# The last half block of attention values in two matmul passes, and a reordered epilogue, in a hybrid decoder layer

## The edit

The 64 unused columns of the last key block in `hTa_hi` are filled with the low part of that block's 64 keys (their twins), once, in `last_twins`. One 128-column matmul with the high weights then gives high x high in rows 0 to 63 and low x high in rows 64 to 127, and a second matmul with 64 stationary columns adds high x low to rows 0 to 63: two matmuls for that block in place of three. The factor of the values is repeated for the twin rows (`twin_inv`), and the probabilities of the 64 keys are written twice by one more exponential for each head, in place of the zeros. In the epilogue the squares read the section's bank and write to another (4 to 7), without waiting for the copy; the copies wait for the squares; the last copy stands behind the mean; and the four stores go through two queues.

```diff
@@ -41,6 +41,7 @@
 ODD = NEAR // 2
 KEYS = HALF + ODD
 KB = KEYS // P + 1
+TWIN = KEYS - (KB - 1) * P
 NBLK = SEQ // P
 TOK_A = 6 * P
 DH = 64
@@ -216,7 +217,7 @@
 MK_BANK, MV_BANK = 6, 7
 DK_BANK = {f"dk{g}": 0 if g else 2 for g in range(N_DIL // 2)}
 G_BANK = 3
-O_BANKS = (2, 3, 0, 1)
+O_BANKS, O_SCRAP = (2, 3, 0, 1), (4, 5, 6, 7)
 WB = 4
 DV_BANKS = {"dv0": (0, 1, 6), "dv1": (0, 1, 2), "dv2": (0, 1, 2)}
 LB, TB, OB = 4, 6, 7
@@ -433,7 +434,7 @@
         ssx2 = small[:, 50:60]
         amax, aden, arden = (small[:, 60 + 2 * i:62 + 2 * i] for i in range(3))
         least = ssx2[:, 0:4].rearrange("p (a b) -> p a b", b=2)
-        yst, inv2 = small[:, 66:70], small[:, 70:78]
+        yst, inv2, twin_inv = small[:, 66:70], small[:, 70:78], small[:, 79:80]
         ps = ctx.enter_context(nc.psum_tensor("ps", [P, 8, 512], F32))
         logs = ps[:, 6:8, :].rearrange("p a c -> p (a c)")
 
@@ -470,7 +471,7 @@
         at_hi_done, at_lo_done, gate_w_in, hi_pool, gated = sems("at_hi_done", "at_lo_done", "gate_w_in", "hi_pool", "gated")
         at_hi_early, at_lo_early, half_least = sems("at_hi_early", "at_lo_early", "half_least")
         tab_landed = sems("tab_landed0", "tab_landed1")
-        tab_ready, sc_set, carried = sems("tab_ready", "sc_set", "carried")
+        tab_ready, twins_set, twin_exp, carried = sems("tab_ready", "twins_set", "twin_exp", "carried")
 
         m_turned, m_hi, m_lo, y_copied, y_sq, y_sum, y_var, y_root, y_inv, y_out, out_stored = sems(
             "m_turned", "m_hi", "m_lo", "y_copied", "y_sq", "y_sum", "y_var", "y_root", "y_inv", "y_out", "out_stored")
@@ -625,6 +626,9 @@
                 if u == RAW2_FROM:
                     for c in range(4):
                         sp.dma_start(xres[c], x[0:P, c * 512:(c + 1) * 512]).then_inc(post_in, 16)
+            for c in (1, 3):
+                sp.wait_ge(y_out, c + 1)
+                sp.dma_start(out[:, c * 512:(c + 1) * 512], y[c]).then_inc(out_stored, 16)
 
         @block.gpsimd
         def _(pool):
@@ -803,7 +807,7 @@
                     for i, bank in enumerate(DV_BANKS[name]):
                         for b in (2 * i, 2 * i + 1):
                             last = act.activation(vhl[:, b, 4 * j:4 * j + 4, 0:DH], ps[:, bank, b % 2 * 256:(b % 2 + 1) * 256].rearrange("p (h c) -> p h c", c=DH),
-                                                  ACT.Copy, scale=inv[:, 2 + b:3 + b])
+                                                  ACT.Copy, scale=inv[:, 2 + b:3 + b] if b < KB - 1 else twin_inv)
                         if i < 2:
                             last.then_inc(v_hi, 1)
                 elif kind == "dk":
@@ -822,8 +826,7 @@
                     act.preload_act_table_set("natural_log_exp_and_others")
                 elif kind == "o":
 
-                    act.wait_ge(y_copied, j + 1)
-                    last = act.activation(ps[:, O_BANKS[j], :], ps[:, O_BANKS[j], :], ACT.Square, accum_out=ssx[:, j:j + 1])
+                    last = act.activation(ps[:, O_SCRAP[j], :], ps[:, O_BANKS[j], :], ACT.Square, accum_out=ssx[:, j:j + 1])
                 last.then_inc(evac_act, 1)
 
             def keys_in(h):
@@ -931,8 +934,17 @@
                         act.wait_ge(negmax_done, n + 1)
                         w = KEYS if kind == "dil" else MEM
                         src = sc[:, hd, 0:w] if kind == "dil" else ps[:, LB + hd, 0:MEM]
+                        if kind == "dil":
+
+                            act.activation(sc[:, hd, KEYS:KB * P], sc[:, hd, KEYS - TWIN:KEYS], ACT.Exp, bias=amax[:, hd:hd + 1], scale=-1.0).then_inc(twin_exp, 1)
+                            act.wait_ge(twin_exp, n - N_MEM + 1)
                         act.activation(sc[:, hd, 0:w], src, ACT.Exp, bias=amax[:, hd:hd + 1], scale=-1.0,
                                        accum_out=aden[:, hd:hd + 1]).then_inc(exps, 1)
+
+            def last_twins():
+
+                act.wait_ge(unit_used, END["dk0"])
+                act.activation(hTa_hi[:, :, KEYS:TOK_A], r32(hTa_lo[:, :, KEYS - TWIN:KEYS]), ACT.Copy).then_inc(twins_set, 1)
 
             def mix_hi(r):
 
@@ -969,6 +981,8 @@
                     keys_in(1)
                     copy_low_rank()
                 name, i = sect(u)
+                if u == FIRST["m3"]:
+                    last_twins()
                 for k, _ in steps(u):
                     for h, stage in GLA_AT.get((u, k), ()):
                         gla(h, stage)
@@ -1000,7 +1014,7 @@
             evac("o3")
             act.wait_ge(y_var, 1)
             act.activation(yst[:, 1:2], yst[:, 0:1], ACT.Sqrt).then_inc(y_root, 1)
-            for c in range(4):
+            for c in (0, 2):
                 act.wait_ge(y_out, c + 1)
                 act.dma_start(out[:, c * 512:(c + 1) * 512], y[c]).then_inc(out_stored, 16)
             act.wait_ge(out_stored, 64)
@@ -1104,6 +1118,8 @@
                 c = slice(2, ROWS)
                 inverse_root(var[:, c], root_[:, c], tmp[:, c], inv[:, c], x_inv, 0)
                 diagonals(diag[:, :], NBLK, 2)
+                for r in range(0, P, TWIN):
+                    dve.tensor_copy(twin_inv[r:r + TWIN, :], inv[0:TWIN, KB + 1:KB + 2])
                 dve.tensor_tensor(inv2[:, :], inv[:, c], inv[:, c], ALU.mult).then_inc(x_inv, 1)
 
             def low_rank():
@@ -1158,7 +1174,7 @@
                         for b in (2 * i, 2 * i + 1):
                             v = vhl[:, b, 4 * j:4 * j + 4, :]
                             last = dve.scalar_tensor_tensor(v[:, :, DH:2 * DH], ps[:, bank, b % 2 * 256:(b % 2 + 1) * 256].rearrange("p (h c) -> p h c", c=DH),
-                                                            inv[:, 2 + b:3 + b], r32(v[:, :, 0:DH]), ALU.mult, ALU.subtract)
+                                                            inv[:, 2 + b:3 + b] if b < KB - 1 else twin_inv, r32(v[:, :, 0:DH]), ALU.mult, ALU.subtract)
                         if i < 2:
                             last.then_inc(v_lo, 1)
                 elif kind == "dk":
@@ -1175,6 +1191,7 @@
                     if j == 0:
                         dve.wait_ge(post_in, 128)
                     k8 = "p (k c) -> p k c"
+                    dve.wait_ge(evac_act, SEC_NO[name] + 1)
                     dve.tensor_tensor(y[j].rearrange(k8, k=KT // 2), ps[:, O_BANKS[j], :].rearrange(k8, k=KT // 2), wpost[j], ALU.mult).then_inc(y_copied, 1)
                     return
                 last.then_inc(evac_dve, 1)
@@ -1317,7 +1334,6 @@
                     half = LOGITS_BY_HALF.index(k)
                     c = slice(half * (KEYS // 2), (half + 1) * (KEYS // 2))
                     if half == 0:
-                        carry(sc_set, 1)
                         carry(tab_ready, 2 * g + 2)
                     carry(logits, 2 * a + half + 1)
                     for hd in range(2):
@@ -1384,10 +1400,6 @@
                         scores_lo(0, NBLK, True)
                     if name == "dv0" and k == NORM_AT:
                         gla_norm()
-                    if name == "dv2" and k == 0:
-
-                        dve.wait_ge(g_mixed, 1)
-                        dve.memset(sc[:, :, KEYS:KB * P], 0.0).then_inc(sc_set, 1)
                     if att_step(u, k):
                         attention(*att_step(u, k))
                 if (name, i) in O_COPIES:
@@ -1398,14 +1410,15 @@
                     gate_mix(GATE_AT[u])
                 if u in MIX_TURNS:
                     mix_lo(MIX_TURNS[u])
-            evac("o3")
 
             dve.wait_ge(evac_act, SEC_NO["o3"] + 1)
             dve.tensor_reduce(yst[:, 0:1], ssx[:, 0:4], AXX, ALU.add).then_inc(y_sum, 1)
             dve.wait_ge(y_sum, 1)
             dve.tensor_scalar(yst[:, 0:1], yst[:, 0:1], 1.0 / D, EPS, ALU.mult, ALU.add).then_inc(y_var, 1)
+            evac("o3")
             dve.wait_ge(y_root, 1)
             inverse_root(yst[:, 0:1], yst[:, 1:2], yst[:, 2:3], yst[:, 3:4], y_inv, 0)
+            dve.wait_ge(y_copied, 4)
             for c in range(4):
                 dve.scalar_tensor_tensor(y[c], y[c], yst[:, 3:4], xres[c], ALU.mult, ALU.add).then_inc(y_out, 1)
 
@@ -1492,10 +1505,16 @@
                             pe.wait_ge(evac_act, SEC_NO[f"dv{j - 1}"] + 1)
                             pe.wait_ge(evac_dve, SEC_NO[f"dv{j - 1}"] + 1)
 
+                        if b == KB - 1:
+
+                            pe.wait_ge(twins_set, 1)
+                            if not final:
+                                pe.matmul(out_, thi, whi, start=False, stop=False)
+                            mm = pe.matmul(out_[0:TWIN], thi[:, 0:TWIN], wlo, start=False, stop=False)
+                            return pe.matmul(out_, thi, whi, start=False, stop=True) if final else mm
                         pe.matmul(out_, thi, whi, start=first and b % 2 == 0, stop=False)
                         pe.matmul(out_, thi, wlo, start=False, stop=False)
-                        mm = pe.matmul(out_, tlo, whi, start=False, stop=final and b % 2 == 1)
-                    return mm
```

(1 more changed line is left out.)

## The computation

```python
h = rmsnorm(x, norm_pre_w)
dq, dk, dv, gq, gk, gv, g_lr, mq, gate = split(h @ w_in)       # x: (1024, 2048)
a = dilated_attention(dq * 64**-0.5, dk, dv, rel_bias)          # 12 heads of 64
o_gla = gla_attention(...)                                      # 4 heads, 128 keys / 256 values wide
o_mem = memory_attention(...)                                   # 4 heads into 256 memory tokens
mix = concatenate([a, o_gla, o_mem])
y = (mix * silu(gate)) @ w_out                                  # (1024, 2048)
return x + rmsnorm(y, norm_post_w)
```

## The kernel as it stood

| what | us |
|---|---|
| timed, median of 3 (lowest, highest) | 662.23 (660.0, 662.23) |
| the profiled execution, device time | 659.11 |
| its span on the core shown | 657.2 |
| TensorE busy (span 656.6 on the page's core) | 633.2 (96%) |
| GpSimd, ScalarE, VectorE busy | 390.0, 356.9, 286.8 |
| TensorE's share of the chain that ended last | 83% |

### Profiler output for the unedited kernel

One profiled execution on the slowest core, in us unless ns is written; L12 is line 12 of the kernel. 1 busy time (PEld: TensorE's weight loads), 2 busy tenths in 40 slices (PEclk: granted clock), 3 DMA queues, 4 the chain that ended last, 5 costly groups with the idle time before them and its releaser, 6 DMA issues.

```text
span 656.6 us, 10636 instructions; the slowest of 8 cores (655.6 to 657.2 us)
## 1 busy us (share of the span) xinstructions
PE 633.2 (96%) x3902; PEld 561.6 (86%) x3902; DVE 286.8 (44%) x516; ACT 356.9 (54%) x678; POOL 390.0 (59%) x332
## 2 busy tenths in 40 slices
PE   6999999999989999999999999999999999999893
PEld 6888988888978888888899989999979999999672
DVE  3898545545693222222302322221334443443796
ACT  5898355755963445444544645455374443443763
POOL 2343427637656656556466667575696775776682
PEclk8999999999999999999999999999999999999998
DMA  8999533543464777776766767664857533556882
GB/s 220 290 245 251 145 98 98 163 138 98 130 168 129 198 201 193 206 184 198 199 171 171 206 170 194 173 166 142 219 140 174 162 117 91 170 155 195 228 237 64
DMA packets 65878, 113.18 MB, mean 172 GB/s; under 512 B 12087, under 2 KB 18423, under 8 KB 65828
## 3 DMA queue, kind: packets, MB, share of 16 engines
q1 hardware_dynamic: 62704, 106.10, 59.2%
q0 software_dynamic: 2000, 4.79, 3.0%
q10 hardware_dynamic: 1124, 1.63, 1.0%
HBM read 111.39 MB, written 6.99 MB: 180 GB/s over the span
## 4 chain that ended last, share of the span: by engine, by line
PE 83%; DVE 7%; ACT 4%; DMA 3%; issue 2%; POOL 1%; ACTq 0%; DVEq 0%
PE ps L1547 29%; PE ps L1495 5%; PE ps L1497 4%; PE ps L1475 4%; PE ps L1496 4%; PE ps L1478 4%; PE ps L1481 4%; PE ps L1451 4%; PE ps L1449 4%; PE ps L1450 4%; DMA w_raw<-in_w_units 2%; PE ps L1610 2%; ACT w_hi L720 2%; PE ps L1686 1%; PE ps L1677 1%
## 5 line engine op out<-in xcount | busy, mean ns | idle before, releaser
L643 POOL TENSOR_TENSOR w_lo<-w_raw,w_hi 128x512 fp32r<-128x512 f32 x236 | 312.7, 1345 | 192.2 <-ACT w_hi L720 190.6
L720 ACT ACTIVATE w_hi<-w_raw 128x512 fp32r<-128x512 f32 (+1 forms) x314 | 188.4, 623 | 158.3 <-PE ps L1497 44.1
L1547 PE MATMUL ps<-hTa_hi,w_hi 128*128 128x352 f32 (+1 forms) x352 | 92.9, 345 | 4.8 <-ACT hTb_hi L729 3.9
L1037 DVE TENSOR_TENSOR w_lo<-w_raw,w_hi 128x512 fp32r<-128x512 f32 x62 | 57.1, 925 | 78.4 <-ACT w_hi L720 78.1
L1547 PE MATMUL ps<-hTa_lo,w_hi 128*128 128x352 f32 (+1 forms) x352 | 88.1, 332 | 0.2 <-DVE hTb_lo L1049 0.2
L1495 PE MATMUL ps<-w_hi,hTa_hi 128*128 128x256 f32 x288 | 81.6, 283 | 0.7 <-POOL w_lo L643 0.5
L1497 PE MATMUL ps<-w_hi,hTa_lo 128*128 128x256 f32 x288 | 80.2, 279 | 0.0
L1496 PE MATMUL ps<-w_lo,hTa_hi 128*128 128x256 f32 x288 | 80.2, 278 | 0.0
L1547 PE MATMUL ps<-hTa_hi,w_lo 128*128 128x352 f32 (+1 forms) x320 | 79.5, 330 | 0.0
L1547 PEld LDWEIGHTS ps<-hTa_hi,w_hi 128*128 128x128 f32 x352 | 57.7, 189 | 11.7 <-ACT hTb_hi L729 4.3
L1547 PEld LDWEIGHTS ps<-hTa_lo,w_hi 128*128 128x128 f32 x352 | 58.2, 189 | 0.4 <-DVE hTb_lo L1049 0.4
(11 more groups left out here) (255 smaller groups left out, 1210.3 us busy)
## 6 DMA issues: line engine op xcount, KB each, us to landing
w_raw<-in_w_units SPq DMA_DIRECT2D x274, 256.0 KB, 4.1
w_raw<-in_x_units SPq DMA_DIRECT2D x32, 256.0 KB, 4.0
xta<-in_x_t SPq DMA_DIRECT2D x15, 384.0 KB, 5.7
bias_tables<-bias_rows SPq DMA_DIRECT2D x24, 160.0 KB, 4.1
over_v<-in_w_units SPq DMA_DIRECT2D x14, 256.0 KB, 4.7
w_raw<-in_w_units SPq DMA_DIRECT2D x16, 192.0 KB, 5.3
tab<-bias_tables POOLq DMA_DIRECT2D x12, 256.0 KB, 3.4
xtb<-in_x_t SPq DMA_DIRECT2D x16, 128.0 KB, 6.1
```

What stands on the lines that cost most here:

```text
L643: pool.tensor_tensor(low(u), raw(u), r32(w_hi[:, u % PARTS, :]), ALU.subtract).then_inc(lo_pool, 1)
L720: act.activation(dst[:, 0:n], src[:, 0:n], ACT.Copy).then_inc(hi_done, 1)
L1547: mm = pe.matmul(out_, wt, (thi, tlo)[part], start=first and n == 0 and opens, stop=final and n == len(passes) - 1 and closes)
```

## A guess before measuring

TensorE was taken to bound the shortened stage. 5.4 us from matmuls plus 0.8 from the epilogue minus 0.3 for added ScalarE work gave 5.9 us off about 661.3: 655.4 us, range 652.0 to 658.8.

## Timing with the edit

The edit hardly moved the run time (-0.4%).

The changed kernel takes 659.15 us (median of 7 runs, 657.62 to 660.91) against 662.23 us before on the same chip; the ratio is 0.996, interval 0.9946 to 0.9973. By the medians that is 3.1 us and by the ratio 2.6 us, about half of the 5.9 us forecast.

The account below looks back on a forecast made before the run.

Parts of the forecast that it names:

- 48 matmuls off a full TensorE: Value sections: each of 16 steps in three sections loses one of 18 matmuls, 5.4 us, all on the path.
- The price of 0.113 us: Value sections: a 256-column matmul starts every 0.113 us, read from 35 steps between 401.11 and 405.07 us.
- The drain of a partial tile: 64-column matmuls: a partial stationary tile drains TensorE, some 0.35 us each; 48 would add 17 us, ending at 672 us.
- Twelve small exponentials hidden behind TensorE's other work: Heads' chains on half idle ScalarE: each lengthened by some tenths of a us, hidden; 0.3 us left for copy and exponentials.
- The epilogue: After the last matmul: early squares start the mean 1.1 us sooner, about 0.7 us left; second store queue at most 0.2.

## Afterwards

### Why the prediction missed: the saving came, and half of it was given back

I forecast 655.4 us (652.0 to 658.8) with 85% for a gain over 0.5%; the changed kernel took 659.15 us, ratio 0.996 (0.9946 to 0.9973), and on another chip, with an edit that left the order of its instructions as it was, 0.9983 (0.9969 to 0.9997). The main cause is the extra exponential of 64 probabilities, put ahead of the large one in the chain that TensorE's transposes wait for: it cost 2.3 us in five pairs of heads, where I had left 0.3 us for all six. Put alone into the kernel before, it made the time 0.69% longer (665.04 us against 660.91), and this includes the wait of the fourth point below.

- **48 matmuls off a full TensorE, 5.4 us.** Right in kind, too large in size: the value sections went from 152.1 to 147.6 us, 4.5 us. The matmul with 64 stationary columns starts at the usual step, 0.12 us. The price of 0.113 us was not the fault: it came from a short stretch, and over the three sections a step was 0.119 us, so 48 of them are 5.7 us. Of that 1.2 us came back in steps that are somewhat longer now: that of the first matmul of a block is 0.124 us on average, before 0.121, and that from a 512-column matmul of another section into a block of values 0.281, before 0.263. Why they are longer was not tested.
- **The drain of a partial tile, named as the strongest way to the other side.** It did not come: no step beside the 64-column matmul is longer. It was argued from tiles with 64 rows, and those are another case.
- **Twelve small exponentials hidden behind TensorE's other work, 0.3 us left for them.** This step failed. I went by ScalarE's busy share and did not follow a chain. In the kernel before TensorE reached the transposes just as the exponential was done, 1.03 us after its start, so there was no slack at all: with 0.38 us put in front, TensorE's step ahead of the transposes went from 0.25 to 0.63 us, and a pair's period grew by 0.47 us, 2.3 us in five periods (127.5 to 129.9). With the 64 probabilities copied behind the large exponential, in front of the last two transposes only, the five periods were back at 127.5 us. The sixth pair falls into the stretch behind the last keys and has its part in the 1.5 us that this stretch grew.
- **No term for anything else.** The sum assumed that nothing else moves, and this failed too. Behind the last keys TensorE waited 1.96 us for weights and not 0.90, because VectorE's product for the gate started behind a subtraction of GpSimd and not ahead of it (1.37 us and not 0.28). On three cores of the profile the clock then stood at 1.2 GHz and not 2.4 for 3.4 us, 1.5 us more for each of them, and the time is the slowest core's. It is no cost of the changed work: one idle instruction of ScalarE in the kernel before brought the same wait on all eight cores and 0.25% more time, and leaving the extra exponential out of the changed kernel did not remove it. With the idle instruction the stretch from the last pair's queries to TensorE's end grew by 0.7 us on cores that kept the clock, with the extra exponential in place by 1.5.
- **The epilogue, 0.8 us in the sum, 0.7 of it from the squares and 0.1 from the stores.** Right in kind. On every core of the profile the parts are the same: sum of the squares 1.2 us sooner behind the last matmul, the last copy gives 0.3 back, and the last final operation ends 1.0 us sooner behind it. The second queue gave nothing (4.0 us to the end, as before). The changed epilogue alone in the kernel before measured 1.002 (0.9994 to 1.0047), which does not show a gain of 1 us in the time and does not tell it from none.

The sum by stages is -4.5 + 2.3 + 1.5 - 1.2 + 0.3 = -1.6 us, each a median of the cores; the median core's whole span fell by 1.1 us (656.2 to 655.1), as some cores lose more in the pairs. The timed medians gave 3.1 us less on one chip, and the ratio on another is worth 1.1 us. What stays open is how often the clock falls after the 1.96 us wait: on none, two, three, four, five or seven cores of eight in the six profiles that show it. Open too is what a kernel without the wait would take: moving the product for the gate behind the low part of the weights was not tried.

### What to carry to other kernels

A small instruction on a half idle engine is free only if the chain that it joins has slack where the bound engine waits last; find the transposes or matmuls that start right when their input is done, and put added work behind them. When a saving moves little, lay the stages of all cores side by side: here one table showed the saving and two places that gave half of it back. Differences of a quarter of a per cent can come from where an unrelated instruction falls (an idle one cost 0.25% here), so a change should be judged by its own stages as well as by the total.

### What the runs showed of the hardware that was not expected

- ScalarE paused about 0.28 us at places 128 instructions apart in its program (instructions 699, 827 and 955 of the kernel before, counted from 0: a step of 0.34 us behind a semaphore wait, usually 0.06). One added instruction, a semaphore increment, moved the pause off the high part of the last keys, which then started 0.98 us and not 1.26 behind the start of the last key matmul. GpSimd's subtraction then started ahead of VectorE's product and not behind it, and the time grew by 0.25%. What makes ScalarE pause was not tested.
- VectorE's product of two 128x128 tiles in SBUF took 0.28 us when it started first and 1.37 us when GpSimd's subtraction of 128x512 had started 0.18 us before it. The Trainium skill, SBUF — State Buffer, section "SBUF: two separate sides", says that a VectorE operation with two SBUF inputs and a GpSimd operation that reads SBUF share a port pair under an exclusive lock, and that whoever starts first keeps it for the whole instruction. The trace agrees: GpSimd's subtraction ran from 610.11 to 611.51 us, and the product, begun at 610.29, ended at 611.66, 0.15 us behind it.
- After 1.96 us without a matmul the granted clock halved for 3.4 us on some cores; after 0.90 us it did so on none of the cores of the profile before. A longer wait did not make it certain: after 3.57 us one core of the changed kernel kept the full clock, and after 3.50 us one core of the kernel with the exponential alone did not. At the lower clock the step of a 512-column matmul was 0.43 us, at full clock 0.23.
